# Product-key expert layer on eight cores: the second pick by one comparison of two sums, the first pick gathered in two parts by head, the output weight used unit by unit

## The chip, the cores and the metric

The kernel runs as one program on the 8 NeuronCores of one Trainium2 chip, two dies of four cores. Each core computes 64 of the 512 tokens and needs nothing from the others. The metric is device time in microseconds, that of the slowest core.

## The reference, cut to what matters

```python
proj = x @ w_in                      # columns for two attention mixers and their gates
merged = sigmoid(zf) * (fox(...) @ w_br_fox) + sigmoid(zg) * (gla(...) @ w_br_gla)
x1 = layer_norm(ALPHA * x + merged @ w_o)
# expert mixer: 8 heads, two halves of 128 keys each
s = einsum(x1 @ wq, subkeys)                      # (tokens, heads, 2, 128)
top_s, top_i = top_k(s, 16)                       # per half
cand_s = top_s[..., 0, :, None] + top_s[..., 1, None, :]
cand_i = top_i[..., 0, :, None] * 128 + top_i[..., 1, None, :]
best_s, pos = top_k(cand_s.flatten, 16); idx = cand_i[pos]; gate = softmax(best_s)
out = sum over heads, picks: gelu(x1 . u_tab[idx]) * gate * v_tab[idx]
y = layer_norm(ALPHA * x1 + out)
```

The best candidate of a head is the sum of the two best keys, one of each half. The second best is one of two sums: the best of the first half with the second of the second half, or the second of the first half with the best of the second half.

## The kernel before

All weights stream from HBM in 104 pieces of 512 KB (`PIECE_ORDER`), in an order written out by hand in `ORDER`. Two pieces make one chunk of 256 output columns, one piece for each half of the input dimension. SP issues the loads (line 491) into buffers whose reuse `places()` plans; each load waits until the piece that lay there is used. TensorE multiplies piece after piece. `BEHIND` names the extra steps that every engine does behind a chunk: scores, values and gates of the two attention mixers up to about 210 us.

Kinds in `BY_HALVES` are loaded by half: first the four first halves, then the four second halves. So the four units of the output weight `wo` fill four banks side by side. `wo_fold0` and `wo_fold1` stand behind chunk wo2, `wo_fold2` and `wo_fold3` behind wo3. A fold (lines 1288 to 1294) adds the core's own input rows `XN` (scaled by ALPHA) to the bank, adds the odd rows that ScalarE copied (line 621), and takes statistics. Then `x1` (lines 1296 to 1307 and 1023 to 1033) normalises, TensorE does `WARMING` = 3 matmuls whose result nobody reads, turns the rows, and ScalarE and VectorE apply gain and bias. At the kernel's start there are `START_WARMING` = 3 more such matmuls.

The expert mixer's weight `wq` follows in 8 chunks of 2 pieces. Group g holds heads g (partitions 0 to 63) and g + 4 (partitions 64 to 127), the 64 tokens of each. For group 0: ScalarE copies the queries of a head (line 626), TensorE turns them (`turn_queries`), ScalarE copies them again (line 754), TensorE multiplies with the subkeys `sk` (line 1060), and VectorE's `route(0)` finds the picks:

- the best 8 keys of both halves (lines 1371 to 1378) and their places as floats (line 1381);
- the 64 sums (`pair(8)`), and the first expert of both heads (line 1384, `idx_made` 1);
- the best 8 sums (lines 1387, 1388), and in `decode` their experts for picks 1 to 7 (`idx_made` 2);
- picks 8 to 15 from all 256 sums (`idx_made` 3). Groups 1 to 3 are routed in one go each.

POOL (lines 534 to 558) issues one indirect DMA for each of the 64 picks of a partition: 128 rows of 8 KB, one expert's row of `u_tab` and `v_tab` for each partition, into one of 14 tiles of SBUF. `PICKED_AT` says which count of `idx_made` a gather waits for. The first 14 wait besides for the last weight piece that lay in the tile, the others until the tile's earlier content is used (`v_used`). The last 4 picks are gathered as separate u and v halves. VectorE's `weigh` multiplies u with x1 and sums (line 1443), four picks at a time; ScalarE applies gelu; TensorE multiplies the v half (line 1117) into one bank that stays open until the end. Then comes the second normalisation and the store.

The own rows `XN` and the gains `ln_cols` of the first normalisation are loaded by SP behind piece 91 (lines 422 to 428), after the wait for the last value product (`pv_full`) and after the subkeys.

## Time and profile before

| | |
|---|---|
| median of 3 runs (lowest to highest) | 451.5 us (450.6 to 452.55) |
| the profiled execution's own time | 448.35 us |
| its span, slowest of 8 cores (all: 440.0 to 446.6) | 446.6 us |
| TensorE matmul busy | 335.9 us (75%) |
| VectorE busy | 214.1 us (48%) |
| ScalarE busy | 115.6 us (26%) |
| POOL busy | 81.2 us (18%) |
| DMA, mean over the span | 130.23 MB, 292 GB/s |
| of this the gathers (software_dynamic) | 67.11 MB, 44.6% of 16 engines |

The page gives busy time, and the span in 40 slices of 11.2 us with a digit for the busy share of each engine. The windows give the same for stretches of one's choice: busy microseconds and count of instructions of PE, PEld (weight loads), DVE (VectorE), ACT (ScalarE) and POOL, then the granted TensorE clock as a share of 2.4 GHz, the busy share of the 16 DMA engines, and GB/s. A timeline row is start, length, engine, line, operation, tiles and count, and in brackets how long the engine stood idle before and what released it. L883 is line 883 of the kernel before.

### The profile page before, as it was taken

To read this page: it belongs to the slowest core of one execution; us is meant where nothing else is said; L and a number is where in the kernel's file an instruction comes from. 1 tells how busy PE (TensorE), PEld (TensorE's weight loads), DVE (VectorE), ACT (ScalarE), POOL (GpSimd) and SP (SyncE) were. 2 spreads that over 40 slices of the span, in tenths; PEclk is the share of its full clock that TensorE was granted. 3 is DMA by queue.
4 is the path that set the end of the run, shared out by engine and by line. 5 is a ranking of instruction groups with operands and counts; after the bars stand their busy time and mean duration, and the time that the engine had idled before them with its cause. 6 is when DMAs were issued, how large, how long until landed. Compare 5 with 4: busy or idle time off the path is not lost.

```text
span 446.6 us, 5840 instructions; the slowest of 8 cores (440.0 to 446.6 us)
## 1 busy us (share of the span) xinstructions
PE 335.9 (75%) x2280; PEld 213.0 (48%) x2280; DVE 214.1 (48%) x490; ACT 115.6 (26%) x205; POOL 81.2 (18%) x99
## 2 busy tenths in 40 slices
PE   7999999999999999999887285264753444545443
PEld 3776788977887697697464241011211111111110
DVE  2625596231522432312535099999744444434462
ACT  3628741324723645302231032111000000000001
POOL 5000000000000000000007402172852343434100
PEclk9999999999999999999989566685965686686768
DMA  6999568882799999399978999999999999999992
GB/s 186 344 336 307 169 204 229 275 287 98 201 334 340 340 314 340 118 275 338 319 268 236 332 343 340 345 316 343 337 340 339 340 342 343 318 340 332 347 317 91
DMA packets 28991, 130.23 MB, mean 292 GB/s; under 512 B 3586, under 2 KB 3906, under 8 KB 21156
## 3 DMA queue, kind: packets, MB, share of 16 engines
q0 software_dynamic: 9792, 67.11, 44.6%
q1 hardware_dynamic: 17412, 59.89, 41.3%
q10 hardware_dynamic: 1760, 2.85, 2.8%
q8 instruction: 18, 0.29, 0.3%
q14 instruction: 9, 0.07, 0.1%
HBM read 129.55 MB, written 0.29 MB: 291 GB/s over the span
## 4 chain that ended last, share of the span: by engine, by line
PE 49%; DMA 28%; DVE 11%; issue 5%; another core or an unknown queue 3%; POOL 1%; ACT 1%; SPq 1%; POOLq 0%; DVEq 0%; ACTq 0%
DMA gathered<-in_uv_tab,expert 17%; PE bank L816 12%; PE bank L867 11%; PE bank L848 10%; DMA gathered<-in_uv_tab,row_of_u_and_v 6%; PE bank L1117 3%; PE bank L883 3%; PE bank L960 3%; DMA piece_raw<-in_w_pieces 3%; DMA ln_gain_bias_cols<-in_ln_cols 2%; DVE u_products L1443 2%; PE bank L833 1%; PE bank L985 1%; PE bank L892 1%
## 5 line engine op out<-in xcount | busy, mean ns | idle before, releaser
L1117 PE MATMUL bank<-gathered,select 128*64 128x512 f32 x256 | 84.4, 821 | 86.9 <-DVE select L1454 86.7
L548 POOL DMA_INDIRECT gathered<-in_uv_tab,expert x60 | 66.2, 1104 | 321.2 <-DVE expert L1384 225.4
L1443 DVE CUSTOM_DVE_ANT_0 u_products<-gathered,x_rows 128x1024 f32<-128x1024 f32 x64 | 77.0, 1225 | 59.6 <-DMA gathered<-in_uv_tab,expert 58.2
L1117 PEld LDWEIGHTS bank<-gathered,select 128*64 128x64 f32 x256 | 23.0, 188 | 149.0 <-DVE select L1454 100.9
L1130 DVE TENSOR_TENSOR piece_lo<-piece_raw,piece_hi 128x1024 fp32r<-128x1024 f32 x19 | 22.7, 1222 | 38.1 <-ACT piece_hi L569 38.1
L784 ACT ACTIVATE coefficients<-u_dots 128x4 f32<-128x4 f32 x16 | 3.3, 205 | 141.7 <-DVE u_dots L1443 141.7
L848 PE MATMUL bank<-piece_hi,xT_hi 128*128 128x256 f32 x128 | 36.6, 286 | 0.0
L848 PE MATMUL bank<-piece_lo,xT_hi 128*128 128x256 f32 x128 | 36.2, 283 | 0.0
L848 PE MATMUL bank<-piece_hi,xT_lo 128*128 128x256 f32 x128 | 36.2, 283 | 0.0
L867 PE MATMUL bank<-piece_raw,x_ownT 128*64 128x256 f32 x288 | 33.1, 381 | 0.0
L816 PE MATMUL bank<-xT_hi,piece_hi 128*128 128x512 f32 x80 | 31.8, 397 | 0.0
L816 PE MATMUL bank<-xT_lo,piece_hi 128*128 128x512 f32 x80 | 31.2, 390 | 0.0
L816 PE MATMUL bank<-xT_hi,piece_lo 128*128 128x512 f32 x80 | 31.2, 389 | 0.0
L848 PEld LDWEIGHTS bank<-piece_hi,xT_hi 128*128 128x128 f32 x128 | 24.5, 192 | 1.5 <-issue 1.2
L867 PEld LDWEIGHTS bank<-piece_raw,x_ownT 128*64 128x64 f32 x288 | 19.8, 137 | 10.6 <-issue 1.4
L569 ACT ACTIVATE piece_hi<-piece_raw 128x1024 fp32r<-128x1024 f32 x19 | 19.8, 1056 | 19.1 <-DMA piece_raw<-in_w_pieces 18.8
L848 PEld LDWEIGHTS bank<-piece_hi,xT_lo 128*128 128x128 f32 x128 | 24.5, 192 | 0.0
L848 PEld LDWEIGHTS bank<-piece_lo,xT_hi 128*128 128x128 f32 x128 | 24.5, 192 | 0.0
L883 PE MATMUL bank<-piece_raw,x1T 128*64 128x256 f32 x128 | 18.1, 441 | 0.2 <-ACT x1T L743 0.2
L816 PEld LDWEIGHTS bank<-xT_hi,piece_hi 128*128 128x128 f32 x80 | 15.0, 188 | 5.1 <-issue 1.1
L816 PEld LDWEIGHTS bank<-xT_hi,piece_lo 128*128 128x128 f32 x80 | 15.0, 188 | 3.2
L816 PEld LDWEIGHTS bank<-xT_lo,piece_hi 128*128 128x128 f32 x80 | 15.0, 188 | 3.0
(252 smaller groups left out, 456.3 us busy)
## 6 DMA issues: line engine op xcount, KB each, us to landing
piece_raw<-in_w_pieces SPq DMA_DIRECT2D x103, 512.0 KB, 12.9
x_rows_raw<-in_x_rows SPq DMA_DIRECT2D x1, 2048.0 KB, 19.5
c_rows<-c_scratch ACTq DMA_DIRECT2D x16, 128.0 KB, 9.1
xT_raw<-in_xT SPq DMA_DIRECT2D x3, 512.0 KB, 10.4
subkeysT<-in_subkeys SPq DMA_DIRECT2D x1, 1024.0 KB, 10.1
gathered<-in_uv_tab,expert POOLq DMA_INDIRECT x60, 26.8
xT_raw<-in_xT SPq DMA_DIRECT2D x2, 256.0 KB, 7.1
piece_raw<-in_w_pieces ACTq DMA_DIRECT2D x2, 256.0 KB, 7.3
```

The lines of the kernel that those rows point to most:

```text
L548: pool.indirect_dma_start(out=tiles[n % TILES][:, :], out_offset=None, in_=uv_tab, in_offset=bass.IndirectOffsetOnAxis(ap=place, axis=0)). ...
L569: act.activation(hi[j % SPLIT][:, :], raw[PLACE[n]][:, :], ACT.Copy).then_inc(S["hi_made"], 1)
L816: mm = pe.matmul(bank[:, :], w[s][:, c], x[:, k, :], start=(k == 0 and part == 0), stop=(k == KD - 1 and part == 2))
L833: mm = pe.matmul(bank[:, :], w[s][:, kk * COLS + blk * P:kk * COLS + (blk + 1) * P], x[:, k, :], start=(k == 0 and part == 0), stop=(k == ...
L848: mm = pe.matmul(bank[:, t2 * COLS:(t2 + 1) * COLS], x[:, k, t], w[s][:, c], start=(k == 0 and part == 0), stop=(k == KD - 1 and part == 2))
L867: mm = pe.matmul(bank[e * OWN:(e + 1) * OWN, place:place + COLS], stand, raw[PLACE[n]][:, c], start=begins and kk < 2, stop=k >= KD - 2, s ...
L883: mm = pe.matmul(bank[e * OWN:(e + 1) * OWN, 0:COLS], X1T[:, k, :], raw[PLACE[n]][:, c], start=k < 2, stop=k >= KD - 2)
L892: mm = pe.matmul(bank[r, place:place + moving.shape[-1]], stand[:, r], moving, start=start, stop=stop, skip_group_check=skip_group_check)
L960: mm = pe.matmul(bank[:, j % 2 * COLS:(j % 2 + 1) * COLS], r[:, kb, j * P:(j + 1) * P], a[:, kb, :], start=(kb == 0 and part == 0), stop=( ...
L1117: mm = pe.matmul(PS[0][half * OWN:(half + 1) * OWN, :], sel[b % 2][:, k - first, :], tiles[n % TILES][:, D + half * HALF:D + (half + 1) * ...
L1130: dve.tensor_tensor(lo[j % SPLIT][:, :], raw[PLACE[n]][:, :], hi[j % SPLIT][:, :].bitcast(F32), ALU.subtract).then_inc(S["lo_made"], 1)
L1443: dve.tensor_tensor_reduce(out=u_junk[n % 2][:, :], in0=tiles[n % TILES][:, 0:D], in1=X1[:, :], scale=1.0, scalar=0.0, op0=ALU.mult, op1=A ...
```

## The change

- `wo` leaves `BY_HALVES`: its pieces come as wo0 first half, wo0 second half, wo1 first half and so on, and `wo_fold0` to `wo_fold3` stand behind wo0 to wo3, one each.
- SP issues the own rows and the gains once the last key or value piece is used, ahead of its wait for `pv_full` and of the subkeys.
- Head 0's queries are copied on their own (`first_queries`), its scores are made right behind chunk wq1 into bank 5 (`first_scores`), and VectorE's `first_pick` finds the first expert of head 0 for its 64 partitions (`idx_made` 1). `route(0)` then finds that of head 4 (`idx_made` 2). POOL gathers tile 0 as two indirect DMAs of 64 rows, one for each.
- The second pick of both heads is chosen by comparing the two sums that can be second (`idx_made` 3) and is gathered as soon as it is there; picks 2 to 7 follow from the decode (`idx_made` 4). All later counts move up by two, those of `qt_full`, `qt_made` and `sc_full` by one.
- The second half of the x rows uses bank 5 too and waits for `idx_made` 1.
- `START_WARMING` is 4 instead of 3.

The core of the diff (the allocation of the new small tiles and moved counts in other waits are left out):

```diff
@@ -51,7 +51,7 @@
 AT = {chunk: n for n, chunk in enumerate(ORDER)}
 
 
-BY_HALVES = ("bf", "wo")
+BY_HALVES = ("bf",)
 
 
 def fox_head(i, e):
@@ -80,7 +80,7 @@
     "zg1": "values2 values3", "zf1": "gla_turn0", "zg2": "scores4 scores5 exp4 exp5", "zg3": "gates1",
     "fv2": "probs4 probs5", "zf2": "values4 values5", "zf3": "gates2", "bg0": "scores6 scores7 exp6 exp7",
     "fv3": "probs6 probs7", "bf0": "values6 values7", "bf3": "merged_turn0 merged_turn1",
-    "wo2": "wo_fold0 wo_fold1", "wo3": "wo_fold2 wo_fold3 x10", "wq1": "peer_scores0 x1_rows0",
+    "wo0": "wo_fold0", "wo1": "wo_fold1", "wo2": "wo_fold2", "wo3": "wo_fold3 x10", "wq1": "peer_scores0 x1_rows0",
     "wq6": "peer_scores1 peer_scores2", "wq7": "peer_scores3",
 }
 GLA_TURN_BEFORE = 4
@@ -182,7 +182,7 @@
 TILES, TILES_KB, TILE_KB = 14, 64, 8
 
 
-PICKED_AT = {(0, 0): 1, (0, 1): 2, (0, 8): 3, (1, 0): 4, (2, 0): 5, (3, 0): 6}
+PICKED_AT = {(0, 0): 1, (0, 1): 3, (0, 2): 4, (0, 8): 5, (1, 0): 6, (2, 0): 7, (3, 0): 8}
 BATCHES = [(group, first, first + 4) for group in range(HEAD_GROUPS) for first in range(0, TOPK, 4)]
 APART = len(GATHERS) - 4
 MOST = 4
@@ -190,7 +190,7 @@
 
 
 ROUTE_BEFORE = {1: 2, 3: 3}
-START_WARMING, WARMING = 3, 3
+START_WARMING, WARMING = 4, 3
 X1_BANK = (7, 5)
 
 
...
@@ -422,10 +427,10 @@
                 if n == 2 * AT["wq", 1] + 1:
 
                     sp.wait_ge(S["piece_used"], KV_END)
+                    for dst, src in ((XN[:, :], x_own), (ln_cols[:, :, :], ln1_cols)):
+                        sp.dma_start(dst, src).then_inc(S["late_loaded"], 16)
                     sp.wait_ge(S["pv_full"], PAIRS)
                     sp.dma_start(sk[:, :, :], subkeys).then_inc(S["sk_loaded"], 16)
-                    for dst, src in ((XN[:, :], x_own), (ln_cols[:, :, :], ln1_cols)):
-                        sp.dma_start(dst, src).then_inc(S["late_loaded"], 16)
                 if n == PIECES - 1:
 
                     sp.wait_ge(S["piece_used"], max(m for m in range(PIECES) if SLOT_KB[PLACE[m]] in (0, 4)) + 1)
@@ -544,7 +549,16 @@
 
                     pool.wait_ge(S["idx_made"], PICKED_AT[g, k])
                 place = expert[:, g * TOPK + k:g * TOPK + k + 1]
-                if n < APART:
+                if n == 0:
+
+                    for e in range(2):
+                        r = slice(e * OWN, (e + 1) * OWN)
+                        pool.wait_ge(S["idx_made"], e + 1)
+                        pool.indirect_dma_start(out=tiles[0][r, :], out_offset=None, in_=uv_tab,
+                                                in_offset=bass.IndirectOffsetOnAxis(ap=(expert_of_second if e else expert)[0:OWN, 0:1],
+                                                                                    axis=0)
+                                                ).then_inc(tile_loaded[0], 16)
+                elif n < APART:
                     pool.indirect_dma_start(out=tiles[n % TILES][:, :], out_offset=None, in_=uv_tab,
                                             in_offset=bass.IndirectOffsetOnAxis(ap=place, axis=0)
                                             ).then_inc(tile_loaded[n % TILES], 16)
...
@@ -748,14 +762,22 @@
                         act.activation(X1[:, half * HALF:(half + 1) * HALF], PS[X1_BANK[half]][:, :], ACT.Copy
                                        ).then_inc(S["x1_made"], 1)
                 elif name == "peer_scores":
-                    act.wait_ge(S["qt_full"], i + 1)
+                    act.wait_ge(S["qt_full"], i + 2)
                     if i >= 2:
-                        act.wait_ge(S["sc_full"], i - 1)
-                    act.activation(qT[i % 2][:, :, :, :],
-                                   PS[6 + i % 2][:, 0:COLS].rearrange("p (e a t) -> p e a t", e=2, t=OWN), ACT.Copy
-                                   ).then_inc(S["qt_made"], 1)
+                        act.wait_ge(S["sc_full"], i)
+                    heads = slice(0 if i else 1, 2)
+                    act.activation(qT[i % 2][:, heads, :, :],
+                                   PS[6 + i % 2][:, 0:COLS].rearrange("p (e a t) -> p e a t", e=2, t=OWN)[:, heads, :, :],
+                                   ACT.Copy).then_inc(S["qt_made"], 1)
+
+            def first_queries():
+                act.wait_ge(S["qt_full"], 1)
+                act.activation(qT[0][:, 0, :, :], PS[6][:, 0:P].rearrange("p (a t) -> p a t", t=OWN), ACT.Copy
+                               ).then_inc(S["qt_made"], 1)
 
             def behind(chunk):
+                if ORDER[chunk] == ("wq", 1):
+                    first_queries()
                 for unit in ENDING[chunk]:
                     evacuate(*unit)
                 for e in EXTRAS[chunk]:
@@ -900,6 +922,16 @@
                 for ea in (2 * e, 2 * e + 1):
                     mm = halves(PS[6 + i % 2], ea * OWN, PQ[i % 2][:, ea * P:(ea + 1) * P], FF[:, 0:OWN])
                 return mm
+
+            def first_scores():
+
+
+                pe.wait_ge(S["qt_made"], 1)
+                pe.wait_ge(S["sk_loaded"], 16)
+                for a in range(2):
+                    mm = pe.matmul(PS[5][0:OWN, a * NKEYS:(a + 1) * NKEYS], qT[0][:, 0, a, :], sk[:, a, :],
+                                   start=True, stop=True)
+                mm.then_inc(S["sc_full"], 1)
 
             READY = {"gq": ("xs_made", 1), "gv": ("ax_made", TB), "bf": ("fox_made", PAIRS // 2), "bg": ("gs_made", 1)}
 
@@ -1034,6 +1066,8 @@
                 elif name == "x1_rows":
 
                     for half in range(2):
+                        if X1_BANK[half] == 5:
+                            pe.wait_ge(S["idx_made"], 1)
                         for kk in range(4):
                             for e in range(2):
                                 mm = pe.matmul(PS[X1_BANK[half]][e * OWN:(e + 1) * OWN, kk * P:(kk + 1) * P],
...
@@ -1088,7 +1122,9 @@
                 elif name == WHOLE:
                     own_whole(n, name, i, half)
                     if (i, half) == (1, 0):
-                        turn_queries(0, 0)
+                        turn_queries(0, 0).then_inc(S["qt_full"], 1)
+                    if (i, half) == (1, 1):
+                        first_scores()
                 else:
                     own(n, name, i, half)
                 if n % 2:
@@ -1306,6 +1342,8 @@
                         dve.tensor_scalar(X1T[:, k, :], PS[5][:, kk * OWN:(kk + 1) * OWN], ln_cols[:, 0, k:k + 1],
                                           ln_cols[:, 1, k:k + 1], ALU.mult, ALU.add).then_inc(S["x1t_dve"], 1)
                 elif name == "peer_scores" and i < ROUTED_FIRST:
+                    if i == 0:
+                        first_pick()
                     route(i)
 
             def aggregate(parts, var_sem, rows=P):
@@ -1317,6 +1355,20 @@
 
                 dve.wait_ge(S[std_sem], 1)
                 steps.then(dve.reciprocal(rstd[0:rows, :], rstd[0:rows, :]))
+
+            def first_pick():
+
+
+                dve.wait_ge(S["sc_full"], 1)
+                sc = [PS[5][0:OWN, a * NKEYS:(a + 1) * NKEYS] for a in range(2)]
+                found = [steps.did(dve.max(first_v[:, a, :], sc[a])) for a in range(2)]
+                for a in range(2):
+                    dve.wait_ge(S["dve_step"], found[a])
+                    ins = dve.max_index(first_i[:, a, :], first_v[:, a, :], sc[a])
+                steps.then(ins)
+                steps.then(dve.tensor_copy(first_f[:, :, 0:1], first_i[:, :, 0:1]))
+                dve.scalar_tensor_tensor(out=expert[0:OWN, 0:1], in0=first_f[:, 0, 0:1], scalar=float(NKEYS),
+                                         in1=first_f[:, 1, 0:1], op0=ALU.mult, op1=ALU.add).then_inc(S["idx_made"], 1)
 
             def route(g):
 
...
@@ -1381,12 +1433,27 @@
                     floated = steps.did(dve.tensor_copy(top_f[:, :, 0:8], top_i[:, :, 0:8]))
                     paired = pair(8)
                     done(floated)
-                    dve.scalar_tensor_tensor(out=expert[:, 0:1], in0=top_f[:, 0, 0:1], scalar=float(NKEYS),
-                                             in1=top_f[:, 1, 0:1], op0=ALU.mult, op1=ALU.add).then_inc(S["idx_made"], 1)
+                    r = slice(OWN, P)
+                    dve.scalar_tensor_tensor(out=expert_of_second[:, :], in0=top_f[r, 0, 0:1], scalar=float(NKEYS),
+                                             in1=top_f[r, 1, 0:1], op0=ALU.mult, op1=ALU.add).then_inc(S["idx_made"], 1)
                     done(paired)
-                    steps.then(dve.max(bv[:, 0:8], c8))
+
+
+                    right = steps.did(dve.tensor_tensor(second_pick[:, 0:1], cand8[:, 0, 1:2], cand8[:, 1, 0:1], ALU.is_ge))
+                    for n in range(2):
+                        ends = steps.did(dve.scalar_tensor_tensor(
+                            out=second_pick[:, 1 + n:2 + n], in0=top_f[:, 0, n:n + 1], scalar=float(NKEYS),
+                            in1=top_f[:, 1, 1 - n:2 - n], op0=ALU.mult, op1=ALU.add))
+                    done(ends)
+                    apart = steps.did(dve.tensor_tensor(second_pick[:, 3:4], second_pick[:, 1:2], second_pick[:, 2:3],
+                                                        ALU.subtract))
+                    found = steps.did(dve.max(bv[:, 0:8], c8))
+                    done(apart)
+                    dve.scalar_tensor_tensor(out=expert[:, 1:2], in0=second_pick[:, 3:4], scalar=second_pick[:, 0:1],
+                                             in1=second_pick[:, 2:3], op0=ALU.mult, op1=ALU.add).then_inc(S["idx_made"], 1)
+                    done(found)
                     steps.did(dve.max_index(pos[:, 0:8], bv[:, 0:8], c8))
-                    decode(1, 8, 8)
+                    decode(2, 8, 8)
                 else:
                     steps.did(dve.max_index(top_i[:, 1, 0:8], top_v[:, 1, 0:8], sc[1]))
                 for a in range(2):
...
```

## Rows read from the trace of the kernel before

**Rows 1.** The list of cores: us from first to last instruction, granted TensorE clock.

```profile
core 1: 445.2 us, clock 0.840
...
core 4: 441.9 us, clock 0.870
...
core 7: 446.6 us, clock 0.855
```

**Rows 2.** Windows of core 7, columns as in the first line.

```profile
core 7: us, PE busy (x) PEld busy (x) DVE busy (x) ACT busy (x) POOL busy (x), PEclk, DMA share, GB/s
236.00:237.00 1.00, 1.00 (x12) 0.71 (x10) 0.96 (x5) 0.00 (x0) 0.81 (x1) 1.00 0.78 180
256.00:420.00 164.00, 85.67 (x302) 26.65 (x300) 103.20 (x267) 13.98 (x33) 61.64 (x54) 0.69 0.99 338
```

**Rows 3.** POOL's gathers of core 4, and the first of core 7.

```profile
L548 POOL DMA_INDIRECT gathered<-in_uv_tab,expert x60: 932/938/1987, 230.4 to 389.8; - x60
...
234.21 1.09 POOL L548 DMA_INDIRECT gathered<-in_uv_tab,expert  x1 [225.36 <-DVE expert L1384]
```

**Rows 4.** Windows around the hole, core 1 and then core 7.

```profile
227.00:240.00 13.00, 12.04 (x146) 8.74 (x144) 9.12 (x51) 3.50 (x8) 6.03 (x7) 1.00 0.78 264
...
227.00:240.00 13.00, 12.04 (x137) 8.65 (x135) 7.68 (x44) 3.25 (x8) 4.09 (x5) 0.96 0.64 223
```

**Rows 5.** Timeline of core 7 at the start: start us, us, instruction, idle before.

```profile
1.39 5.17 PE L1067 MATMUL bank<-ones 128*128 128x512 f32 x6 [1.39 <-POOL one_col L504]
...
8.44 0.73 PE L833 MATMUL bank<-xT_hi,piece_hi 128*128 128x512 f32 x2 [1.89 <-ACT piece_hi L585]
```

**Rows 6.** Timeline of core 7, output weight to normalised rows.

```profile
211.44 7.08 PE L867 MATMUL bank<-piece_raw,mergedT 128*64 128x256 f32 x64
...
216.36 0.41 DVE L1288 SCALAR_TENSOR_TENSOR h<-x_own_rows,bank 64x256 f32<-64x256 f32 x1 [5.87 <-DMA ln_gain_bias_cols<-in_ln_cols]
...
221.38 0.26 DVE L1314 BATCH_NORM_AGGREGATE ln_mean_var<-ln_stats 64x2 f32<-64x24 f32 x1
...
222.78 0.91 PE L1031 MATMUL bank<-ident,x_rows 64*128 64x64 f32 x8 [1.49 <-DVE x_rows L1300]
```

**Rows 7.** The chain that ended last on core 7, in order of time.

```profile
189.17 11.71 PE bank L848 x96
...
205.66 10.68 DMA ln_gain_bias_cols<-in_ln_cols
```

**Rows 8.** Timeline of core 7, first picks and second gather.

```profile
228.72 1.03 PE L883 MATMUL bank<-piece_raw,x1T 128*64 128x256 f32 x7
...
231.16 0.66 PE L1060 MATMUL bank<-subkeysT,peer_qT 128*64 128x128 f32 x8 [0.48 <-ACT peer_qT L754]
...
231.87 0.50 DVE L1371 MAX8 top_values<-bank 128x8 f32<-128x128 f32 x2 [7.04 <-PE bank L1060]
...
233.15 0.15 DVE L1384 SCALAR_TENSOR_TENSOR expert<-top_places_f 128x1 uint32<-128x1 f32 x1
...
236.19 0.94 POOL L548 DMA_INDIRECT gathered<-in_uv_tab,expert  x1 [0.89 <-PE bank L883]
```

**Rows 9.** Windows of 222 to 230 us, core 1 and then core 7.

```profile
222.00:230.00 8.00, 6.85 (x80) 5.54 (x82) 2.02 (x9) 2.44 (x7) 0.00 (x0) 1.00 1.00 339
...
222.00:230.00 8.00, 6.78 (x48) 4.24 (x48) 2.24 (x7) 1.89 (x6) 0.00 (x0) 0.79 1.00 347
```

**Rows 10.** The first maxima and the aggregate on core 1, times of start.

```profile
L1371 DVE MAX8 top_values<-bank x8: 278/285/300, 229.4 to 277.4; 128x8 f32<-128x128 f32 x8
...
L1314 DVE BATCH_NORM_AGGREGATE ln_mean_var<-ln_stats x1: 254/254/254, 220.5 to 220.5; 64x2 f32<-64x24 f32 x1
```

**Rows 11.** Core 7: ScalarE's wait, POOL's gather of tile 18, tile 13's landing.

```profile
252.42 0.38 ACT L626 ACTIVATE peer_q_rows<-bank 128x256 f32<-128x256 f32 x1 [12.17 <-remote]
...
289.60 1.92 POOL L548 DMA_INDIRECT gathered<-in_uv_tab,expert  x1 [9.79 <-PE bank L1117]
...
DMA to landing us min/median/max: 28.9/28.9/28.9
```

More of the change, by code:

```diff
@@ L330, in decoder_layer @@
         cand8 = at("candidates_of_8", [P, 8, 8], F32, 22)
+        first_v = at("first_top_values", [OWN, 2, 8], F32, 22.5)
+        first_i = at("first_top_places", [OWN, 2, 8], U32, 22.5625)
+        first_f = at("first_top_places_f", [OWN, 2, 8], F32, 22.625)
+        second_pick = at("second_pick", [P, 4], F32, 22.8125)
+        expert_of_second = at("expert_of_second_head", [OWN, 1], U32, 22.75)
         cleft = at("candidates_left", [P, TOPK * TOPK], F32, 16)
@@ L1046, in extra @@
                     if i >= 2:
-                        pe.wait_ge(S["qt_made"], i - 1)
+                        pe.wait_ge(S["qt_made"], i)
                     if i:
```

10 lines of the change are left out of this document (5 added, 5 removed).

## The prediction

> **What bounds the kernel now.** I read the list of cores first. The time is that of the slowest core: core 7 stands at 446.6 us, core 1 only 1.4 behind, core 4 at 441.9 [rows 1]. Then the slices of the page, where the DMA share is 9 of 10 nearly everywhere behind the middle of the span, and the windows that make it exact: from 256 to 420 us the 16 DMA engines are busy 99% at 338 GB/s [rows 2]. This is the stream of 64 gathered tiles of 1 MB each (128 rows of 8 KB), 1.049 MB / 338 GB/s = 3.1 us a tile. So behind the last weight piece the kernel is a DMA stream, and its end is its start plus its bytes, as long as it never runs dry.
>
> The list of POOL's gathers by core shows that the start passes on. Core 4 issues its first gather at 230.4 and ends 4.7 us ahead of core 7, which issues it at 234.2 [rows 1, 3]: 3.8 us of earlier start, all of it kept. Between the weights and the stream there is a hole: in the 13 us from 227 to 240 the DMA share is 0.64 on core 7, so 0.36 x 13 = 4.7 us lie idle, and 0.78 on core 1, which is 2.9 us [rows 4]. That hole is the most that this change can win on those cores; the weights' own end at about 231.5 is set by bytes and stays.
>
> **The change part by part,** in times of core 7.
>
> *A fourth warming matmul at the start.* One takes 5.17 / 3 = 1.7 us; TensorE is idle 1.89 us after the third, before the first real matmul at 8.44 [rows 5]. It fits with 0.2 us to spare. On a core whose data comes earlier it is late by up to 1.4 us, but TensorE then waits for the second piece anyway. I take 0, bounds -0.3 (a clock kept high) to +0.3.
>
> *Output weight unit by unit, with the own rows loaded first.* Now all four wo units end together with the 64 matmuls at 211.44 + 7.08 = 218.5, and VectorE folds them in a row of four times 1.25 us from 216.36, which starts when the DMA of rows and gains lands; the aggregate stands at 221.38 [rows 6, 7]. Changed, unit 0 is full at 211.44 + 7.08 / 4 = 213.2 and the others 1.77 apart. A fold takes 1.25, less than 1.77, so only the last stands behind the matmuls: 218.6 + two operations of 0.43, the statistics of 0.43 and 0.1 of waits = 219.95. That is 1.4 us earlier. The matmul count, the pieces' slots and the tiles' last pieces stay as they are; a unit's bank is still four units from its next use. ScalarE's copies (0.38 each) come one per unit and are hidden by the same 1.77. The load: SP issues the gains at 205.66, behind its wait for the last value product and behind 1 MB of subkeys; changed, it issues own rows and gains ahead of both, once the last key/value piece is used, at 189.17 + 11.71 = 200.9 [rows 7]. Behind the transfers already queued (landing took 10.7 us from 205.66, the subkeys among it) it lands near 212, before the fold of unit 0 at 213.2. Even if it landed at 214.8 the last fold would not be late. The twelve wq pieces are issued 1.2 us earlier in a queue that is full anyway: 0. If no cover held there the fold would start at 216.4 as now and the part be worth 0.
>
> *First pick by itself.* Now the scores of both heads come after ScalarE's copy, two turns and another copy: the wq1 matmuls end at 229.75, the 8 score instructions start at 231.16, VectorE starts at 231.87 and the first expert is there at 233.3 [rows 8]. Changed, the first head's queries are turned and copied under the second half of wq1 (the same two short steps that now fill 229.75 to 231.16), so 4 score instructions, half of 0.66, follow at once and VectorE starts at 229.75 + 0.35 + 0.15 = 230.25: 1.6 us earlier. The pick is the same row of operations, 1.43 us. I find nothing queued that it hurts: VectorE was idle 7.0 us there; TensorE is 0.35 later with both heads' scores; the second half of the x rows waits for the pick only at a point that TensorE reaches 1.4 us after the pick is done. The load of the first tile is now two gathers of 64 rows. POOL starts 0.91 after the index, takes 1.09, and data flow 2.0 after its start (234.21 to 236.2, the first slice with a DMA share) [rows 2, 3].
>
> *Second head and second pick.* The second head's expert comes at 233.3 - 1.4 + 0.35 = 232.25. Its gather starts at 233.15 and flows at 235.15, while the first half (0.52 MB, 1.55 us) flows from 233.2 to 234.75: a gap of 0.4. The second pick replaces one maximum, its search and a decode of nine operations (from 233.3 to about 235.4, 0.8 before POOL's second start at 236.19 [rows 8]) by a comparison, two sums, a difference and one product, about 0.9 us by the 0.15 of such an operation [rows 8] and its waits. So tile 1 can go at once behind POOL's 0.94 us per issue and a short gap, and tile 2 waits for the decode until about 235.1, when 1.55 + 3.1 us of data are still ahead: no gap. The decode ends 0.7 us later relative to its start, hidden by tiles 0 and 1. POOL has one issue more, about 1.2 us, against 3.1 us a tile: 0.
>
> The Trainium skill speaks against this split: "DMA: Bandwidth & Descriptors", Rules for kernel authors, says of two transfers to disjoint partition halves not to bother, since they serialise on the same engines. No row here shows a half tile; in its own terms the split is worth nothing, which is rival B.
>
> *TensorE's clock.* In 222 to 230 the granted clock of core 7 is 0.79 (between levels: 2.4 GHz for most of it, 1.2 GHz for some 3 us), that of core 1 is 1.00 [rows 9]. From aggregate to first maximum core 7 needs 231.9 - 221.4 = 10.5 us, core 1 229.4 - 220.5 = 8.9 [rows 6, 8, 10]: the low level costs 1.6 us. It is granted after TensorE was idle for 1.49 us, from 221.3 to 222.8, waiting for the normalised rows [rows 6]. With the folds 1.4 us earlier these rows stand at 221.25 just as the warming matmuls end, and most of that idle is gone. I take it that the clock stays at 2.4 GHz; bounds 0 to 1.6.
>
> *Sum.* Core 7: 1.4 + 1.6 + 1.6 = 4.6 of earlier start (within the hole of 4.7), less the gap of 0.4 = 4.2, span 442.4. Core 1, with no low clock to lose: 3.0 - 0.4 = 2.6 (hole 2.9), span 442.6, now the slowest. The slowest span falls 446.6 - 442.6 = 4.0. The profiled execution took 448.35 for its 446.6, the runs' median is 451.5; a difference counts alike in both: 448.35 - 4.0 = 444.35, and 451.5 - 4.0 = 447.5.
>
> **The rivals.**
>
> *A, the clock still falls on a late core.* For it: idle before is only shortened, and nothing in the change holds the clock up on purpose there. Then core 7 gains 2.6: 444.0, that is 2.6 off, 448.9.
>
> *B, the halves give nothing by themselves,* and the stream starts with the second head. Core 1: 1.4 - 0.35 = 1.05, core 7 1.05 + 1.6 = 2.65: the slowest is 444.15, 2.45 off: 449.05. A and B together leave 1.05: 450.4. Against B: a half tile keeps the engines busy 1.55 us at the stream's rate.
>
> *C, slower.* Core 7's TensorE stands in the queries' turn behind the first gathers; ScalarE waits 12.17 us for it with an unknown releaser, from 240.25 on, 4 us after the first gather flowed [rows 11]. The change brings gathers upon more of the wq matmuls. What decides is tile 18, whose gather waits for a used tile: it is issued at 289.60 and flows at 291.6; tile 13 landed at 253.86 + 28.9 = 282.8, four more at 3.1 make 295.2. The slack is 3.6 us. A stall that grows by less than 3.6 costs nothing, by 7.6 (3.6 plus the win of 4.0) it eats the win. One more stall of 12.17 gives 12.17 - 3.6 - 4.0 = +4.6: 456.1. Against it: core 4 starts its gathers 3.8 us earlier and ends well ahead of it.
>
> *D, no change:* the stream is started early but starves by 3 to 4 us at tile 18 or its first tiles go slower; about 451.
>
> **How the numbers follow.** Forecast 0.52 (447.5, own range 446.5 to 448.5); A or B alone 0.22 (449.0); both, or D, 0.13 (450.4 to 451.5); C 0.07 (456.1); more than forecast, as the holes of the other cores allow, 0.06 (446). Half a percent, about what a measurement of this kernel can tell from no change, is 2.3 us: faster means under 449.2. Faster: 0.48 + 0.14 + 0.06 = 0.68; same: 0.04 + 0.08 + 0.13 = 0.25; slower 0.07. The range 446.0 to 451.0 leaves out C, and a little of D and of the last case.
>
> **What would show it.** Right: the aggregate near 220 on core 7, own rows landed by 213, first maximum 4.6 us earlier, a first half gather under 231, the DMA share of 227 to 240 above 0.9 on the late cores, granted clock 1.00 from 222 to 230. Wrong: a share that stays at 0 for 2 us between the two halves (B), a clock of 0.8 there (A), a DMA share under 0.9 near 275 or 290 (C, D).

## The result, and the profile after

The changed kernel takes 448.99 us (median of 8 runs, 448.33 as the fastest); the kernel before, in turns with it, takes 451.28. The ratio is 0.9949 with a 95% interval of 0.9926 to 0.9971: 2.3 us faster, where 4.0 were forecast. A second set, the first experiment below, gave the same: 448.75 against 451.26, ratio 0.9946 [0.9926, 0.9966]. An execution now and then is slowed by a lower granted clock on some cores (467.18 us here, 480.51 for the kernel before); such runs count in neither the ratios nor the means below.

The profiled execution took 448.78 us, a usual run of its kernel. That of before took 448.35, some 3 us under its own kernel's median, so the two spans side by side hide the gain. The means over the runs don't: in the second set the mean core (the mean of the eight spans, over the runs) ends at 446.8 before and at 444.2 changed.

Some cores of the list, changed kernel, against [rows 1]:

```profile
core 1: 445.7 us, clock 0.876
core 2: 447.0 us, clock 0.868
core 3: 446.8 us, clock 0.874
...
core 7: 446.3 us, clock 0.866
```

Up to the first gather, everything is where it was forecast. Core 7, VectorE's timeline, against [rows 6, 8]:

```profile
213.61 0.41 DVE L1324 SCALAR_TENSOR_TENSOR h<-x_own_rows,bank 64x256 f32<-64x256 f32 x1 [3.01 <-DMA ln_gain_bias_cols<-in_ln_cols]
...
218.75 0.41 DVE L1324 SCALAR_TENSOR_TENSOR h<-x_own_rows,bank 64x256 f32<-64x256 f32 x1 [0.41 <-PE bank L889]
...
220.10 0.26 DVE L1352 BATCH_NORM_AGGREGATE ln_mean_var<-ln_stats 64x2 f32<-64x24 f32 x1
...
227.17 0.49 DVE L1364 MAX8 first_top_values<-bank 64x8 f32<-64x128 f32 x2 [3.62 <-PE bank L932]
...
228.42 0.15 DVE L1370 SCALAR_TENSOR_TENSOR expert<-first_top_places_f 64x1 uint32<-64x1 f32 x1
...
230.28 0.15 DVE L1437 SCALAR_TENSOR_TENSOR expert_of_second_head<-top_places_f 64x1 uint32<-64x1 f32 x1
```

The aggregate starts at 220.10 (forecast 219.95), the last fold now waits 0.41 us for its own unit and no longer for the rows, and the first maximum starts at 227.17 (forecast 231.87 - 4.6 = 227.27). POOL on the same core, against [rows 3, 8]:

```profile
229.51 1.06 POOL L557 DMA_INDIRECT gathered<-in_uv_tab,expert  x1 [220.57 <-DVE expert L1370]
230.84 0.91 POOL L557 DMA_INDIRECT gathered<-in_uv_tab,expert_of_second_head  x1 [0.27 <-issue]
232.06 0.95 POOL L562 DMA_INDIRECT gathered<-in_uv_tab,expert  x1 [0.31 <-issue]
233.87 0.94 POOL L562 DMA_INDIRECT gathered<-in_uv_tab,expert  x1 [0.86 <-PE bank L905]
```

Tile 0's two halves and tile 1 are issued back to back, and the first gather starts 4.7 us earlier than before. The windows of core 7, against [rows 4, 9]:

```profile
222.00:230.00 8.00, 7.22 (x90) 6.23 (x92) 3.52 (x19) 2.86 (x9) 0.49 (x1) 1.00 1.00 341
227.00:240.00 13.00, 12.09 (x146) 8.79 (x144) 11.07 (x64) 3.53 (x9) 7.70 (x9) 1.00 1.04 255
```

The granted clock is 1.00, as it is on all eight cores (before, 0.79 on five), and the DMA share is at its full value where the hole was (the GB/s rose less, from 223 to 255; the bytes are counted further down). So the start was won. What follows shows where it was given back. Core 1, windows of 280 to 292 us, where tile 18 should arrive:

```profile
280.00:288.00 8.00, 2.86 (x8) 1.00 (x10) 7.70 (x15) 0.67 (x2) 0.60 (x1) 0.52 0.97 308
288.00:289.00 1.00, 1.00 (x4) 0.24 (x2) 1.00 (x3) 0.00 (x0) 1.00 (x1) 0.50 0.70 238
289.00:290.00 1.00, 1.00 (x4) 0.24 (x2) 0.73 (x3) 0.28 (x2) 0.73 (x2) 0.50 0.11 41
290.00:291.00 1.00, 1.00 (x6) 0.33 (x4) 0.97 (x6) 1.00 (x1) 0.72 (x2) 0.68 0.36 41
291.00:292.00 1.00, 1.00 (x8) 0.33 (x6) 1.00 (x7) 0.21 (x1) 0.75 (x1) 1.00 0.64 139
```

The four slices lack 0.30 + 0.89 + 0.64 + 0.36 = 2.2 us of DMA. POOL says why: it asked for tile 17 at 276.61 and for tile 18 only at 287.40, when a used tile came free. Tile 18 takes the place of tile 4, so it waits for TensorE's product with tile 4.

```profile
276.61 1.01 POOL L562 DMA_INDIRECT gathered<-in_uv_tab,expert  x1 [0.27 <-issue]
287.40 1.93 POOL L562 DMA_INDIRECT gathered<-in_uv_tab,expert  x1 [9.79 <-PE bank L1153]
```

And behind that wait stands the stall of TensorE that [rows 11] showed from ScalarE's side. Core 1's TensorE, matmuls of the second wq unit:

```profile
228.94 3.89 PE L905 MATMUL bank<-piece_raw,x1T 128*64 128x256 f32 x33
233.15 1.88 PE L905 MATMUL bank<-piece_raw,x1T 128*64 128x256 f32 x6 [0.32 <-issue]
...
242.77 0.66 PE L905 MATMUL bank<-piece_raw,x1T 128*64 128x256 f32 x1 [1.51 <-issue]
244.93 0.58 PE L905 MATMUL bank<-piece_raw,x1T 128*64 128x256 f32 x1 [1.50 <-issue]
246.38 5.38 PE L905 MATMUL bank<-piece_raw,x1T 128*64 128x256 f32 x30 [0.87 <-issue]
```

From 235 to 246 us TensorE starts ten matmuls, where 33 took 3.89 us just before, and waits for nothing that the profile shows ("issue"). In these two profiles the four cores of one die do this (die 0 here, die 1 in the profile of before, with gaps of 4 to 8 us in sum); the other die has no such gap at all. The "remote" that [rows 11] name as what ScalarE waits for is then no other core: the cores send each other nothing, and the copy waits for these matmuls. On the stalled die the products with the gathered tiles start at 269 to 271 us, on the other at 256 to 257.

The bytes moved by 300 us tell what each die won. Windows of 226 to 300 us, core 6 (no stall) and core 1 (stalled) of the changed kernel:

```profile
226.00:300.00 74.00, 42.85 (x301) 19.83 (x297) 61.97 (x235) 16.17 (x34) 30.62 (x30) 0.79 0.99 329
...
226.00:300.00 74.00, 41.41 (x274) 20.19 (x274) 53.10 (x219) 14.40 (x31) 26.57 (x27) 0.78 0.94 302
```

Over those 74 us the cores of before moved 23.0 MB on the average of the die without the stall and 22.9 on the stalled one. Changed, the die without the stall moves 24.05 MB, 1.0 more, or 3.0 us of stream at 338 GB/s; the stalled die 23.3 MB, 0.4 more, or 1.3 us. The slowest core is the one that counts: it lies on die 0, the die stalled in the profile, in all 7 runs of the first set, and in the second set, where the profile has the stall on die 1, on that die in 10 of 11.

### The profile page after: what moved, and what is told of

Its sections match the earlier page's. It is cut to its first block, busy times and chain, and to the rows that moved or that the text cites. A ratio compares the mean times of both kernels' runs of the same rounds, so it can differ in the third digit from the quotient of the medians.

```text
span 447.0 us, 5868 instructions; the slowest of 8 cores (440.9 to 447.0 us)
## 1 busy us (share of the span) xinstructions
PE 336.3 (75%) x2286; PEld 210.8 (47%) x2286; DVE 216.6 (48%) x503; ACT 115.9 (26%) x206; POOL 83.9 (19%) x100
## 4 chain that ended last, share of the span: by engine, by line
PE 53%; DMA 26%; DVE 10%; issue 6%; POOL 1%; ACT 1%; POOLq 0%; SPq 0%; DVEq 0%; ACTq 0%
DMA gathered<-in_uv_tab,expert 18%; PE bank L889 14%; PE bank L838 12%; PE bank L870 10%; DMA gathered<-in_uv_tab,row_of_u_and_v 6%; PE bank L905 4%; PE bank L1153 3%; PE bank L992 3%; DMA piece_raw<-in_w_pieces 3%; DVE u_products L1510 2%; PE bank L914 1%; PE bank L855 1%; PE bank L1017 1%; POOL gathered L570 1%; PE bank L1035 1%
## 5 line engine op out<-in xcount | busy, mean ns | idle before, releaser
L1153 PE MATMUL bank<-gathered,select 128*64 128x512 f32 x256 | 86.5, 839 | 88.7 <-DVE select L1521 88.5
L1153 PEld LDWEIGHTS bank<-gathered,select 128*64 128x64 f32 x256 | 23.2, 191 | 152.7 <-DVE select L1521 103.8
L562 POOL DMA_INDIRECT gathered<-in_uv_tab,expert x59 | 66.4, 1126 | 97.9 <-PE bank L1153 84.5
L557 POOL DMA_INDIRECT gathered<-in_uv_tab,expert x1 | 1.1, 1067 | 220.9 <-DVE expert L1370 220.9
L905 PE MATMUL bank<-piece_raw,x1T 128*64 128x256 f32 x128 | 21.7, 430 | 6.0 <-issue 5.1
L889 PEld LDWEIGHTS bank<-piece_raw,x_ownT 128*64 128x64 f32 x288 | 19.8, 137 | 10.6 <-issue 1.4
L905 PEld LDWEIGHTS bank<-piece_raw,x1T 128*64 128x64 f32 x128 | 11.4, 151 | 14.9 <-issue 12.7
## 6 DMA issues: line engine op xcount, KB each, us to landing
xT_raw<-in_xT SPq DMA_DIRECT2D x3, 512.0 KB, 10.4
```

What stands on the lines that cost most here:

```text
L562: pool.indirect_dma_start(out=tiles[n % TILES][:, :], out_offset=None, in_=uv_tab, in_offset=bass.IndirectOffsetOnAxis(ap=place, axis=0)). ...
L889: mm = pe.matmul(bank[e * OWN:(e + 1) * OWN, place:place + COLS], stand, raw[PLACE[n]][:, c], start=begins and kk < 2, stop=k >= KD - 2, s ...
L905: mm = pe.matmul(bank[e * OWN:(e + 1) * OWN, 0:COLS], X1T[:, k, :], raw[PLACE[n]][:, c], start=k < 2, stop=k >= KD - 2)
L1153: mm = pe.matmul(PS[0][half * OWN:(half + 1) * OWN, :], sel[b % 2][:, k - first, :], tiles[n % TILES][:, D + half * HALF:D + (half + 1) * ...
```

## The experiments

My theory (T1): what is missing from the forecast is lost at tile 18 on the die whose TensorE stalls. The rival (T2): the stream itself is slower. The numbers by die below are means of the cores' spans over the runs. Only the profiled run shows which die stalls; that it is the same one in the other runs of its kernel is taken from their spans.

### The changed kernel again

No edit. 

> The changed kernel as it is, to stand beside the others of this batch on one chip. Both theories expect its measured 2.3 us under the kernel before. T1 (the hole ahead of the gathers was filled as forecast, and what is missing is given back at tile 18 by the cores whose TensorE begins its products late): the cores that start the u products at about 250 us keep the DMA queues full between 280 and 300 us, and those that start them near 265 us show one or two slices of 1 us under 0.5 of DMA share at 288 to 292 us, some 2 us of stream lost, and are the slowest. T2 (the stream itself runs slower once it starts earlier): every core, with the late start or without, moves about 1% less per us from 300 to 430 us than the kernel before (330 to 335 GB/s against 335 to 338).

Measured: 448.75 us, ratio 0.9946 [0.9926, 0.9966]. This time die 1 stalled in the profile, and it is die 1 that is longer on average: 445.0 against 443.4. In the first set the profile had the stall on die 0, with 445.4 against 443.5. In the kernel before the dies are level on this chip, 446.7 and 446.9, although in its profile one of them stalls nearly as long. So the undisturbed die has won 3.2 us, the stalled one 1.8. Core 7, window of 290 to 300 us, stalled and starved, and the same window of before, stalled but fed:

```profile
290.00:300.00 10.00, 5.13 (x24) 1.34 (x20) 9.38 (x45) 1.49 (x2) 6.98 (x8) 0.99 0.80 242
```

```profile
290.00:300.00 10.00, 7.13 (x28) 2.03 (x24) 9.45 (x40) 1.49 (x2) 7.79 (x8) 0.84 0.98 313
```

T2's sign is there as well, but small: 300 to 430 us ran at 332 to 335 GB/s here against 335 to 338 before, about 1% of 130 us.

### Routing a batch later

```diff
-ROUTE_BEFORE = {1: 2, 3: 3}
+ROUTE_BEFORE = {2: 2, 4: 3}
```

> Routing of head group 2 is put behind batch 1 of the products instead of ahead of it, and that of group 3 ahead of batch 4 instead of 3, so that VectorE frees the tiles of the first batches and the gathers from tile 18 on are asked for some 8 us earlier. T1: the starvation at 288 to 292 us is gone on the late cores, and the kernel is about 1.5 to 2 us faster than the changed one (447.0 to 447.5 us where that has 449.0). T2: the stream is bound by its own rate, no difference beyond 0.5 us. A third outcome: TensorE and VectorE are not ready for group 2 when its tiles come, and the loss moves to a later tile (same or up to 3 us slower).

Measured: 447.91 us, ratio 0.9932 [0.9913, 0.9951]. Core 7, on the stalled die, now asks for tile 18 at 279.63 (288.39 in the run beside it):

```profile
279.63 0.94 POOL L562 DMA_INDIRECT gathered<-in_uv_tab,expert  x1 [0.27 <-issue]
```

No core's DMA share is under 0.98 from 280 to 300 us. The stalled die falls from 445.0 to 443.8, the other rises from 443.4 to 444.0. T1's mechanism is there; the gain on the whole, 0.8 us, is under the 1.5 to 2 that I expected, and inside the noise, as the two intervals overlap. In the means the other die is 0.5 us later.

### Gathers paced, four apart

```diff
+                    if n >= 5:
+                        pool.wait_ge(tile_loaded[n - 4], 16)
```

> GpSimd asks for tile n (5 to 13) only once tile n-4 has landed, so that fewer gathers are outstanding at 235 to 290 us, in place of 14 asked for ahead. If the late start of the u products on one die (its TensorE held until 264 us by data from another core) is something queued behind the many gathers, the u products start at about 250 us on all cores and the slowest core gains 1.5 to 2 us (T1). If not, the start stays at 264 to 266 us on one die and the time is the changed kernel's, or up to 2 us worse where four outstanding gathers don't keep the queues full. T2 expects that fewer outstanding gathers leave the GB/s of 226 to 252 us at about 300.

Measured: 447.68 us, ratio 0.9915 [0.9890, 0.9940], 1.1 us under the changed kernel beside it, where I had expected 1.5 to 2; the intervals overlap here too. The stall itself shrinks. Core 5, the longest of this profile:

```profile
234.00 0.59 PE L907 MATMUL bank<-piece_raw,x1T 128*64 128x256 f32 x3 [0.24 <-issue]
...
236.61 0.70 PE L907 MATMUL bank<-piece_raw,x1T 128*64 128x256 f32 x2 [1.29 <-issue]
238.09 6.81 PE L907 MATMUL bank<-piece_raw,x1T 128*64 128x256 f32 x38 [0.78 <-issue]
```

The gaps are 1.6 to 2.6 us in sum instead of 3.6 to 7.7, and the stalled die's products start at 259.5 to 262.6 instead of 268.6 to 271.6 (not at 250, as I had expected for all cores). No core starves (0.98 or more from 280 to 300 us), and the dies are level, 443.4 and 442.9, so the stalled one has won 2.1. The length of TensorE's stall follows the number of gathers outstanding. T2 predicted 300 GB/s for 226 to 252 here; it was 292 to 322, which doesn't tell the theories apart.

### Tile 0 as one gather

```diff
-                    for e in range(2):
-                        r = slice(e * OWN, (e + 1) * OWN)
-                        pool.wait_ge(S["idx_made"], e + 1)
-                        pool.indirect_dma_start(out=tiles[0][r, :], ...)
+                    pool.wait_ge(S["idx_made"], 2)
+                    pool.indirect_dma_start(out=tiles[0][:, :], ...)
```

> Tile 0 is again one gather of 128 rows, asked for when the pick of both heads is there, and all else is as changed. If the split brings what it should (the early half's 1.3 us of stream ahead of the rest), the DMA share of 227 to 240 us falls by some 10% of 13 us and the time rises by about 1 us (T1, and against my rival that halves give nothing). If halves to 64 partitions move no faster alone than waiting for the whole (the rival), the time is within 0.3 us of the changed kernel's.

Measured: 447.92 us, ratio 0.9929 [0.9911, 0.9947], no slower than with the halves, 0.8 us faster if anything. Taken alone this speaks for my rival B. The bytes say otherwise. Core 0, on the undisturbed die, 226 to 300 us, with halves and then with one gather:

```profile
226.00:300.00 74.00, 43.17 (x309) 20.35 (x305) 62.35 (x236) 16.21 (x34) 30.16 (x31) 0.77 0.99 331
```

```profile
226.00:300.00 74.00, 42.85 (x300) 19.70 (x296) 62.19 (x236) 16.02 (x34) 30.71 (x30) 0.77 0.96 321
```

On that die the halves are 0.3 MB ahead on average, 0.9 us, and its cores end 0.9 us earlier (443.4 against 444.3). On the stalled die the order is reversed, 445.0 against 444.4: with one gather, started 1.7 us later on average, no core starves. The earlier start is worth its time on one die and is lost at tile 18 on the other. It is lost twice over, as the halves make the stall itself longer. First gather and gather of tile 18 on core 7, with halves and then with one gather:

```profile
228.39 1.07 POOL L557 DMA_INDIRECT gathered<-in_uv_tab,expert  x1 [219.28 <-DVE expert L1370]
...
288.39 1.93 POOL L562 DMA_INDIRECT gathered<-in_uv_tab,expert  x1 [9.45 <-PE bank L1153]
```

```profile
231.52 1.09 POOL L555 DMA_INDIRECT gathered<-in_uv_tab,expert  x1 [223.12 <-DVE expert L1448]
...
287.27 1.93 POOL L559 DMA_INDIRECT gathered<-in_uv_tab,expert  x1 [9.79 <-PE bank L1150]
```

Over the stalled die tile 18 is asked for 2.1 us earlier with one gather, at 284.8 against 286.9, although the stream starts later. From TensorE's transposes of x1T to its first product the stalled cores need 42.2 us on average with the halves and 40.3 without. The same split runs through all the profiles without pacing: 41.9 to 42.7 in the five with halves, 40.3 to 40.9 in the three without.

### The output weight alone, and the picks alone

The first is the kernel before with this part of the change and nothing else:

```diff
-BY_HALVES = ("bf", "wo")
+BY_HALVES = ("bf",)
-    "wo2": "wo_fold0 wo_fold1", "wo3": "wo_fold2 wo_fold3 x10",
+    "wo0": "wo_fold0", "wo1": "wo_fold1", "wo2": "wo_fold2", "wo3": "wo_fold3 x10",
+                    for dst, src in ((XN[:, :], x_own), (ln_cols[:, :, :], ln1_cols)):
+                        sp.dma_start(dst, src).then_inc(S["late_loaded"], 16)
                     sp.wait_ge(S["pv_full"], PAIRS)
                     sp.dma_start(sk[:, :, :], subkeys).then_inc(S["sk_loaded"], 16)
-                    for dst, src in ((XN[:, :], x_own), (ln_cols[:, :, :], ln1_cols)):
-                        sp.dma_start(dst, src).then_inc(S["late_loaded"], 16)
```

> The kernel before with the output weight used unit by unit and the core's own rows asked for ahead of the subkeys, and neither pick changed. Forecast by the terms of my sum: the aggregate at about 219.9 us, the clock of 222 to 230 us at 2.4 GHz, first gather 1.4 us (plus up to 1.6 us from the clock) earlier than before, so 448.5 to 450 us. If the picks alone carry the gain: within 0.5 us of the kernel before (451.2).

The second is the changed kernel without it and with three warming matmuls (the diff above the other way round, and START_WARMING 4 back to 3).

> The changed kernel with the output weight used in halves again, the own rows asked for after the subkeys, and the start warming of before: the picks alone. By my terms: first gather 1.6 us earlier, tile 1 no longer 1.5 us behind, the low clock of 222 to 230 us still there, so 449.3 to 449.8 us. If the halves add nothing to the stream: 450.5 us or more.

Measured, on a chip where the kernel before takes 448.31: the weight alone 446.46, ratio 0.9963 [0.9946, 0.9979]; the picks alone 448.13, ratio 0.9991 [0.9979, 1.0003]. The expected times were for a chip at 451.3 and are read 3 us lower here: 445.5 to 447 held for the first kernel, 446.3 to 446.8 did not for the second, whose interval takes in no change; it lies where I had put it for halves that add nothing. Core 7 with the weight alone:

```profile
219.02 0.25 DVE L1314 BATCH_NORM_AGGREGATE ln_mean_var<-ln_stats 64x2 f32<-64x24 f32 x1
...
227.91 0.49 DVE L1371 MAX8 top_values<-bank 128x8 f32<-128x128 f32 x2 [5.43 <-PE bank L1060]
```

From aggregate to first maximum it takes 8.9 us, on every core; in the kernel before it took 8.9 on three cores and 10.4 to 10.6 on five, and with the picks alone 7.1 on four and 8.6 to 8.75 on the other four. So the clock's 1.6 us comes with the weight part, as forecast, and the pick's 1.8 adds to it. Then why are the picks alone worth nothing? Core 7 of that kernel, 290 to 300 us:

```profile
290.00:300.00 10.00, 8.53 (x30) 2.31 (x26) 9.45 (x38) 1.49 (x2) 7.35 (x7) 0.79 0.63 213
```

3.7 us of DMA are missing there. This core's stall is the longest of all profiles, 45.2 us from the transposes to the first product. By die, the picks alone win 1.7 us on the undisturbed one (442.5 against 444.2) and 0.4 on the stalled (444.4 against 444.8). The weight alone, whose gathers start only 1.8 us earlier on average, leaves the stall as it was (40.7 us), stays inside the slack and wins 1.7 and 2.0.

### Later routing and pacing together

The edits of the two experiments above, both. 

> Gathers paced four apart and the routing of groups 2 and 3 a batch later, together. The paced kernel showed no slice under 0.9 of DMA share at 280 to 300 us, and the routed one none either. If starvation at tile 18 was all that both removed: no better than the paced one (446.9 to 447.7 us). If each removes something of its own: 446.5 us or less.

Measured: ratio 0.9927 [0.9900, 0.9953] (445.13 us where before takes 448.31). Not better than pacing alone (0.9915), which fits that both remove the same thing.

### Paced by three

```diff
+                    if n >= 4:
+                        pool.wait_ge(tile_loaded[n - 3], 16)
```

> GpSimd asks for tile n (4 to 13) only once tile n-3 has landed: fewer gathers outstanding still. TensorE's gaps of no visible wait (7 us in sum on the late die as changed, 1.6 to 2.6 us paced by four) shrink further, to under 1.5 us, and the u products start by 258 us on all cores, if they come from the number of gathers outstanding. Time as paced by four (447.7 us) or up to 0.5 us better, as there is no starvation left to remove; up to 1 us worse if three outstanding gathers leave the DMA queues empty between them (share under 0.97 at 238 to 280 us).

Measured: 444.51 us, ratio 0.9907 [0.9888, 0.9925], so 3.8 us in medians and 4.0 in the mean slowest core (442.7 against 446.7). Gaps of 0 to 1.2 us, products from 254.8 to 258.8 on all cores, dies level at 441.1 and 441.2. With most of the stall out of the way the change and this wait are together worth what the change was forecast to be worth, on this chip; in the repeat on another chip, below, it is 3.2 us in medians. No run of the changed kernel without the wait stands beside these two on their chips.

### The kernel before, paced by three

The same two lines in the kernel before. 

> The kernel before with its gathers paced three apart and nothing else. In its profile the stall of TensorE on one die was as long (7 us of gaps, products from 268 to 273 us instead of 256 to 259), yet no slice of 280 to 300 us starved (0.96 or more). If the stall costs only by starving the stream at tile 18 (my reading): no gain beyond 0.7 us. If it costs in other ways as well (later products on one die, work at the end): 1.5 us or more faster than before.

Measured: 451.64 against 450.82, ratio 1.0013 [0.9996, 1.0030]. The stall is gone (no gap before 280 us on any core, products at 257.6 to 260.4) and nothing is won. So in the kernel before, 13 us of stall on one die cost little or nothing, and a gain of pacing shows only behind an earlier stream. The ratio alone doesn't prove it, as pacing by three has a price of its own. Core 5, 252 to 280 us, paced and then as before:

```profile
252.00:280.00 28.00, 13.20 (x34) 3.64 (x34) 26.21 (x78) 6.26 (x13) 12.04 (x11) 0.58 0.98 326
```

```profile
252.00:280.00 28.00, 17.54 (x98) 7.98 (x98) 22.63 (x90) 7.60 (x16) 5.43 (x6) 0.65 0.99 341
```

4% less over 28 us is 1.2 us on this core; the mean of the eight cores is 321 against 340 GB/s, 1.6 us. Up to that much gain from the missing stall could be hidden in this ratio. What speaks for none are the rows of the kernel before without pacing: its stalled cores show no starving stretch (a DMA share of 0.96 or more from 280 to 290 and from 290 to 300 us), and its dies end within 0.6 us of each other on all three chips. Paced by four, the changed kernel ran the same stretch at 334 to 339.

### Paced by three, with and without the halves

> The changed kernel paced three apart, tile 0 as one gather of 128 rows once both heads' picks are there. With the starvation out of the way this prices the split. By the stream (0.6 MB more moved by 300 us on the undisturbed die with the split): 1 to 1.7 us slower than the same with halves. If halves really give nothing: within 0.4 us of it.

> The changed kernel paced three apart again, as the control for the two runs beside it, on another chip: ratio 0.988 to 0.993 to the kernel before, as in the first run of it (0.9907).

Measured on one chip, before at 450.82: one gather 449.38, ratio 0.9970 [0.9954, 0.9987]; halves 447.67, ratio 0.9934 [0.9908, 0.9959]. The intervals just overlap; the mean core ends at 445.2 and 443.9, a difference of 1.35 us. Bytes of 226 to 300 us: 23.2 and 23.7 MB, 0.5 apart, 1.5 us. (The 0.6 MB in my expectation were summed over overlapping windows; 226 to 300 us alone gives 0.3 for the undisturbed die of the earlier pair.) So with the starvation gone the split is worth some 1.4 us, and the result of the one-gather kernel above is best read as two effects that cancelled. The control lies inside its expected range but is weaker than its first run, 0.9934 against 0.9907, with intervals that overlap.

### TensorE's program moved

```diff
-            for _ in range(START_WARMING):
-                pe.matmul(PS[4][:, :], ones[:, 0:P], ones[:, :], start=True, stop=True)
+            for _ in range(START_WARMING + 16):
+                pe.matmul(PS[4][:, 0:96], ones[:, 0:P], ones[:, 0:96], start=True, stop=True)
```

> The changed kernel with the four warming matmuls of 512 columns at the start cut into 20 of 96 (about the same columns in all, ones into a bank that nobody reads), so that every later instruction of TensorE stands 16 matmuls further on in its program. The gaps with no visible wait began 64 or 65 matmuls after the x1T transposes' first on the earliest cores of the stalled die. If TensorE lacks its next instructions there (they come through the DMA engines, in pieces that lie at fixed places of the program): the first gap moves to another place, 16 matmuls nearer, or one piece less that further away, and no core begins at 64 or 65. If it is slowed by something that begins at a time (data, power, memory contention): it stays at 64 to 73.

Measured: the first gap stays where it was. Core 5, from the warming to the first gaps:

```profile
1.39 6.75 PE L1101 MATMUL bank<-ones 128*128 128x96 f32 x40 [1.39 <-POOL one_col L509]
```

```profile
227.97 1.92 PE L1073 MATMUL bank<-ident,x1T 128*64 128x128 f32 x32
229.72 3.97 PE L905 MATMUL bank<-piece_raw,x1T 128*64 128x256 f32 x33
234.02 1.42 PE L905 MATMUL bank<-piece_raw,x1T 128*64 128x256 f32 x6 [0.33 <-issue]
```

32 + 33 = 65 matmuls, as in the changed kernel; the four cores of the stalled die have their first gap at 65, 72, 72 and 73. But the 20 matmuls are 40 records where four had been 8, so the shift was 32 records, not the 16 that I wrote; instructions that come in pieces of 32 such records or fewer could look the same. The run speaks against larger pieces at fixed places and no more. Its time, 450.01 us, is a single value.

## Why the prediction was right in part and wrong in part

- **Output weight and own rows, 1.4 us:** held. From the last gated rows to the aggregate 11.44 us before (11.59 on core 7), 10.2 now, so 1.25 us on most cores and 1.4 on core 7. The rows landed at 213.6 and not at 212, at no cost.
- **First pick, 1.6 us:** held; 8.88 to 7.07 us at the full clock, 1.8.
- **The clock, 1.6 us:** held on all five cores that had the low level, and it hangs on the weight part, as said. Rival A did not come.
- **Warming:** no time either way that the runs can show.
- **The halves:** a gap of 0.4 was forecast; the DMA share of core 7 shows none (0.93 or more in each us from 228 to 235). Rival B, after the Trainium skill ("DMA: Bandwidth & Descriptors", Rules for kernel authors: not to bother with two transfers to disjoint partition halves), seemed right in the unpaced pair and is wrong in the paced one, by 1.35 us; here the measurement decides. The rule gives as its reason that the two serialise, which costs nothing here: the point of the split is that the first half can go before the second half's index exists.
- **The hole of 4.7 us:** filled by its DMA share. By bytes the undisturbed die won 3.0 us, by spans 3.2, against a forecast of 2.6 on a core without the low clock and 4.2 on core 7. Core 7 itself went from 310 to 319 GB/s over 226 to 300 us, 0.7 MB or 2.0 us, so its 4.2 isn't borne out by its bytes.
- **The step that failed is the slack at tile 18, in rival C.** I worked it out as 3.6 us and set only a growth of the stall against it: a growth of less than 3.6 was to cost nothing. But the slack is the distance between two things, and the change moves them by different amounts: the stream's first 18 tiles end 3.8 us earlier on the stalled die (first gathers at 228.7 on average instead of 232.5), while the gather of tile 18, bound to TensorE's stall, comes only 0.65 us earlier (287.04 instead of 287.69). 3.6 - 3.8 + 0.65 leaves half a microsecond on average and less than nothing on the cores whose gathers start first: core 1 lacks 2.2 us of DMA. Two things stand in that 0.65. TensorE itself comes 2.1 us earlier (the x1T transposes start at 227.9 on average instead of 230.0), which alone would have left 3.6 - 3.8 + 2.1 = 1.9 us. And the stall grew, as C said: from the transposes to the first product the stalled cores need 40.6 to 41.0 us before and 40.8 to 44.0 changed (28 us without a stall), 1.5 more on average. So a growth of well under 3.6 was enough, because the earlier stream had used up half of the slack first. D named the starvation, at a size of 3 to 4 us and a small chance; it belonged into the forecast. Against the 3.2 us of the other die it costs the stalled one 1.4, and more on the cores that start first.
- **The sum:** 4.0 forecast, 2.3 measured (2.5 in the second set). In the slowest core, averaged over the runs, it is 3.6 paced by four, and 4.0 and 3.3 paced by three on two other chips; part of the price of pacing is in these.

That the profiled run of before was 3 us faster than its median did no harm: differences were taken within it.

## What to carry to other kernels

When a stage is moved forward, list every later point where its stream waits for something that moves less than it does, and subtract the difference of the two shifts from each slack, before asking how much a stall may grow; a stall that costs nothing today is a bound on the next gain. An edit that tests as worth nothing can be worth its full price once the bound behind it is gone, so test it again then (the halves: 0 and then 1.4 us). And ask for data only as far ahead as it takes to keep the queues full: four tiles outstanding fed the stream as well as up to eleven (24.2 against 24.0 MB by 300 us on the undisturbed die) and cut TensorE's stall; three slowed the stream of the kernel before by some 1.6 us between 252 and 280 us.

## What the runs showed of the hardware

TensorE was held up for some 13 us with no wait in its records, at worst ten matmuls in 11 us, on all four cores of one die and, but for one gap of 0.5 us, on none of the other, beginning 5 to 9 us after the first gather. It follows the number of gathers outstanding: sums of 3.6 to 10.1 us of such gaps with up to eleven, 0.8 to 2.6 with four, 0 to 1.3 with three. The start of the gathers matters too: with the halves it comes 0.8 us behind TensorE's transposes instead of 2.6, the first gap comes after 65 to 82 matmuls instead of 94 to 115, and the whole takes 1 to 2 us longer. Which die it is varies: die 1 in the profile of before, die 0 in that of the changed kernel, die 1 wherever it shows in the later ones. The page of the changed kernel lists queues of the kind "instruction" beside those of the data:

```profile
q8 instruction: 18, 0.29, 0.3%
q14 instruction: 9, 0.07, 0.1%
```

The Trainium skill ("Runtime: NRT & Kernel Launch", Instruction fetch mechanics) says that each engine fetches its next instructions over a DMA queue of its own. The rows show such queues, not what waits for them. A fetch that stands behind gathers would explain gaps without a wait; it is an explanation only, since the one run made for it could not decide, and why it is one die is open too.

The DMA share alone overstated the win: core 7's 227 to 240 us went from 0.64 to 1.04 of busy share, but from 223 to only 255 GB/s. The bytes of a longer stretch, 226 to 300 us, agree with the spans of the dies within 0.5 us. And the last 1% of the stream's rate behind 300 us, some 1 us, which T2 would have, stays unexplained: the kernel paced by three has 336 GB/s there on one chip and 334 on another, so the rate differs as much between chips as between kernels.
